# One inversion of 32x32 diagonal blocks, and branch products ordered by output half, in a hybrid decoder block

### What is the reference?

```python
# gated DeltaNet, 4 heads of 128, chunks of 64 tokens
a_strict = where(strict, einsum('bhnid,bhnjd->bhnij', k_beta, k) * decay, 0)
t_inv = triangular_solve(a_strict + eye, eye, left_side=True, lower=True)
u = t_inv @ (v * beta);  w = t_inv @ (k_beta * exp(g))
# scan over chunks: v_new = u_c - w_c @ S; o = q exp(g) S + attn v_new; S = S exp(g_last) + kd^T v_new
...
# merge, output projection, sandwich norms, MLP
merged = gate0 * (y_a @ w_br_gdn) + gate1 * (y_b @ w_br_nsa) + gate2 * (y_c @ w_br_sb)
x = x + rms_norm(merged @ w_out, g_mix_post)
h = rms_norm(x, g_ff_pre)
x = x + rms_norm(square(relu(h @ w_ff1)) @ w_ff2, g_ff_post)
```

### Which lines change?

In the delta stage the diagonal blocks are 32x32 and all eight token tiles are inverted at once, in 62 VectorE operations. ScalarE copies the blocks out, where VectorE masked and summed them; level 4 is gone, with its products, its transposes and their masks. The slices are dealt out anew: 18 follow each pair of Gram tiles (20 before), and 164 stand beside the inversion. The 18 `keep_busy` products ahead of the first pair are gone.

In attention, the delta output is turned before the last piece of gate products, and GpSimd splits two slabs of the late stage where it split one. In the late stage the branch products run by output half (three branches for columns 0 to 511, then three for the rest); the first half of `merged` is turned between them and the second between the two halves of the output product, and 18 `keep_busy` products go. The input of the MLP is `y*g_post*g_ff*r + x*g_ff`; its own norm is applied as the scale of the Relu, and `x1` is made later. 22 `keep_busy` products there become 18 and 8.

```diff
-        SOLVED = 16
+        SOLVED = 32
...
-        GROUPS, GT = 2, TB // 2
         blk_in = nc.dram_tensor("blk_in", (TB, P, GH, SOLVED), F32).ap()
-        blk_out = nc.dram_tensor("blk_out", (GROUPS, P, SOLVED, SOLVED), F32).ap()
+        blk_out = nc.dram_tensor("blk_out", (P, SOLVED, SOLVED), F32).ap()
 
         PAIRS = TB // 2
-        LV = range(4, 7)
+        LV = range(5, 7)
...
+        INVERTED, STORED = 1, 17
+        def blocks_in(eng, heads, lo, hi):
+            eng.wait_ge(blk_stored, 16 * hi)
+            for h in heads:
+                eng.dma_start(blA[32 * h + 4 * lo:32 * h + 4 * hi],
+                              blk_in[lo:hi, :, h].rearrange("t (b j) i -> (t b) j i", j=SOLVED)).then_inc(blk_loaded, 16)
+        def blocks_back(eng, c, lo, hi, landed):
+            eng.wait_ge(solved, STORED)
+            src = blk_out.rearrange("(h2 c t p b) j i -> c p (b j) t h2 i", h2=2, c=2, t=TB, p=2)
+            for p in range(2):
+                for h2 in range(2):
+                    eng.dma_start(D32[HB[c], lo:hi, 2 * h2 + p], src[c, p][:, lo:hi, h2]).then_inc(landed, 16)
...
-        FILL = {"tokB": 14, "xzB": 6, "y4B": 6, "z4B": 6, "t4B": 6, "y5B": 6, "z5B": 6, "t5B": 6, "y6B": 6, "z6B": 3} | {
-            n: 8 for n in SCAN}
-        weights = [10] * (TB - 1) + [44] + [FILL.get(n, 0.5) + (24 if (q, n) == (0, "z6B") else 0) for q in range(PAIRS) for n in PE_STEPS]
-        FIRST_SLICES = 36
+        FILL = {"tokB": 14, "xzB": 6, "y5B": 6, "z5B": 6, "t5B": 6, "y6B": 6, "z6B": 3} | {n: 8 for n in SCAN}
+        weights = [1, 17] * (PAIRS - 1) + [1, 24] + [FILL.get(n, 0.5) for q in range(PAIRS) for n in PE_STEPS]
+        BEFORE_BACK = 9 * PER_JOB
+        FIRST_SLICES, BESIDE_SOLVE, SOLVE_AT = 36, 164, POINTS.index("0tokB")
         fixed, flexible = sum(weights[:TB]), sum(weights[TB:])
-        SCALE = (SLICES - FIRST_SLICES - fixed) / flexible
+        SCALE = (SLICES - FIRST_SLICES - fixed - BESIDE_SOLVE) / flexible
         slices_after = [FIRST_SLICES + sum(weights[:i + 1]) if i < TB else
-                        FIRST_SLICES + fixed + round(sum(weights[TB:i + 1]) * SCALE) for i in range(len(weights))]
...
-            def blocks_in(g):
...
+            def blocks_stored(t):
+                pre_set(sp, "blocks", t)
+                sp.dma_start(blk_in[t], D32[:, t]).then_inc(blk_stored, 16)
             for piece in range(AHEAD_IN):
                 piece_in(piece)
-            for q in range(AHEAD_IN):
-                if q == 1:
-                    blocks_in(0)
-                if q == 2:
-                    blocks_out(0)
-                piece_out(q)
-                piece_in(q + AHEAD_IN)
-                if q == 2:
-                    blocks_in(1)
-            blocks_out(1)
+            for t in (0, 1):
+                blocks_stored(t)
+            piece_out(0)
+            piece_in(4)
+            for t in range(2, 6):
+                blocks_stored(t)
+            blocks_in(sp, range(GH), 0, 6)
+            for t in (6, 7):
+                blocks_stored(t)
+            blocks_in(sp, (0, 1), 6, 8)
+            piece_out(1)
+            piece_in(5)
+            piece_out(2)
+            piece_in(6)
+            piece_out(3)
+            piece_in(7)
+            sp.wait_ge(solved, INVERTED)
+            sp.dma_start(blk_out, R[:]).then_inc(solved, 16)
+            blocks_back(sp, 0, 0, 2, first_loaded)
+            for c in range(2):
...
-                    idle_slices(pe, slices_before("0tokA"), 18)
...
+            def diagonal(t):
+                PV.wait(act, t // 2, "a" + "AB"[t % 2])
+                for r in range(0, P, SOLVED):
+                    last = copy(D32[r:r + SOLVED, t], AC[t][r:r + SOLVED, :, r % HALF:r % HALF + SOLVED])
+                last.then_inc(pre_act, 1)
...
+            catch_up("0tokA")
+            blocks_in(act, (2, 3), 6, 8)
+            halves_to(BEFORE_BACK)
+            blocks_back(act, 1, 0, 2, first_loaded)
...
-                    PV.wait(dve, q, "a" + x)
-                    PV.done(tt(U[ab][:], AC[t][:], mask("d16"), ALU.mult))
-                    PV.wait(dve, q, "m" + x)
-                    PV.done(nc.vector.tensor_reduce(D16[:, t], U[ab][:].rearrange("p h (m i) -> p h i m", i=SOLVED), AX_X, ALU.add))
-            def solve(g):
-                if g:
-                    dve.wait_ge(out_stored, 16 * g)
+            def solve():
                 flat = R[:].rearrange("p j i -> p (j i)")
                 dstep(nc.vector.memset(flat, 0.0))
                 dstep(nc.vector.memset(flat[:, 0:SOLVED * SOLVED:SOLVED + 1], 1.0))
-                dve.wait_ge(blk_loaded, 16 * GH * (g + 1))
+                dve.wait_ge(blk_loaded, 2 * 16 * GH)
                 for j in range(SOLVED - 1):
                     n, w = j + 1, SOLVED - 1 - j
-                    prod = outer[:, 0:n, 0:w]
+                    prod = outer[:, 0:n * w].rearrange("p (n w) -> p n w", w=w)
...
-            for q in range(PAIRS - 1):
+            for q in range(PAIRS):
                 decay(q)
                 prepare(q)
-            decay(PAIRS - 1)
-            solve(0)
-            prepare(PAIRS - 1)
             for q in range(PAIRS):
-                levels_of(q, lambda: solve(1) if q == 0 else None)
+                token_major(q)
+                if q == 0:
+                    solve()
+                levels_of(q)
                 scan(q)
...
             SB.wait(pool, SU - 1, "z")
-            pool.wait_ge(ring_in[0], 16)
...
+            for i in range(2):
+                if i:
+                    UN.wait(pool, NH // 2 - 1, "out")
+                pool.wait_ge(ring_in[i], 16)
+                for j in range(SLABS):
+                    cast = nc.gpsimd.tensor_copy(late_hi[i][:, j], ring[i][:, j])
+                cast.then_inc(late_high, 1)
+                pool.wait_ge(late_high, i + 1)
+                for c in range(2 * SLABS):
+                    j, cols = c // 2, slice(256 * (c % 2), 256 * (c % 2) + 256)
+                    low = nc.gpsimd.tensor_tensor(late_lo[i][:, j, cols], ring[i][:, j, cols],
+                                                  late_hi[i][:, j, cols].bitcast(F32), ALU.subtract)
+                low.then_inc(late_low, 1)
+        def pool_late(pool):
+            pool.wait_ge(gains_in, 48)
+            nc.gpsimd.tensor_tensor(xg[:], x_own[:], g_ff[:], ALU.mult).then_inc(gains_ok, 1)
+            pool.wait_ge(gains_ok, 1)
+            nc.gpsimd.tensor_tensor(g_ff[:], g_ff[:], g_post[:], ALU.mult).then_inc(gains_ok, 1)
...
-            pe.wait_ge(gate_out, N_GATE)
-            for k in range(4):
-                last = nc.tensor.transpose(bank4(6)[:, k], o_own[:, k], ident[:])
-            last.then_inc(y_turned, 1)
+                if h == Y_TURN - 1:
+                    pe.wait_ge(gate_out, N_GATE - 1)
+                    for k in range(4):
+                        last = nc.tensor.transpose(bank4(6)[:, k], o_own[:, k], ident[:])
+                    last.then_inc(y_turned, 1)
+                if h == Y_TURN:
+                    pe_gate(pe, h)
...
+        OUT_BANK, H2_BANK = (0, 2), (3, 1)
...
-            for b in range(3):
-                pe.wait_ge(y_low, b + 1)
-                for half in range(2):
-                    product(2 * b + half, y_hi[b], y_lo[b], 2 * b + half)
-            keep_busy(PS[:, 7, 0:P], 18)
-            for half in range(2):
+            def turn_merged(half):
                 pe.wait_ge(m_ok, half + 1)
                 turn(pair(3), merged, all8[4 * half:4 * half + 4]).then_inc(m_turned, 1)
+            for half in range(2):
+                for n, b in enumerate(BRANCHES):
+                    pe.wait_ge(y_low, n + 1)
+                    product(2 * n + half, y_hi[b], y_lo[b], 3 * half + n)
+                    if (half, n) == (1, 1):
+                        turn_merged(0)
             for q in range(2):
                 pe.wait_ge(m_low, q + 1)
                 for half in range(2):
-                    product(half, m_hi, m_lo, 2 * E_OUT + 2 * q + half, 4 * q, q == 0, q == 1)
-            keep_busy(PS[:, 4, 0:P], 22)
+                    product(OUT_BANK[half], m_hi, m_lo, 2 * E_OUT + 2 * q + half, 4 * q, q == 0, q == 1)
+                if q == 0:
+                    turn_merged(1)
+            keep_busy(PS[:, 4, 0:P], 18)
             for half in range(2):
                 pe.wait_ge(h2_ok, half + 1)
-                turn(pair(1), h2, all8[4 * half:4 * half + 4]).then_inc(h2_turned, 1)
+                turn(bank4(H2_BANK[half]).rearrange("p k n -> p (k n)"), h2[:, HALVES[half]], quarter).then_inc(h2_turned, 1)
+            keep_busy(PS[:, 5, 0:P], 8)
...
-                    nc.scalar.activation(acts[s % 2][:], bank4(4 + s % 2), ACT.Relu).then_inc(relu_ok, 1)
+                    if s == 0:
+                        act.wait_ge(rms_r, 2)
+                    nc.scalar.activation(acts[s % 2][:], bank4(4 + s % 2), ACT.Relu, scale=fin[:, 7:8]).then_inc(relu_ok, 1)
...
+            def merge(half, n):
```

(112 more changed lines are left out.)

154 lines of the change are left out of this document (60 added, 94 removed).

### Where does the old version spend its time?

How to read it: one execution, slowest core, us unless ns; L and a number is a source line. 1 busy time by engine, 2 the same in 40 slices (tenths; PEclk the granted TensorE clock), 3 DMA queues, 4 the chain that set the end, 5 groups by cost and what they waited for, 6 DMA issues and landing times.

```text
span 720.1 us, 10404 instructions; the slowest of 8 cores (698.2 to 720.1 us)
## 1 busy us (share of the span) xinstructions
PE 683.4 (95%) x4275; PEld 536.4 (74%) x4275; DVE 415.6 (58%) x616; ACT 294.5 (41%) x381; POOL 155.7 (22%) x188
## 2 busy tenths in 40 slices
PE   7999999999899999999999999699998999999996
PEld 6886668887777788787888656365676787888884
DVE  4715306465996523242333568968842987787873
ACT  5512143234121211112121558546645754766661
POOL 2322222454332223133230032741300000000000
PEclk9999999999999999999999999889999887888887
DMA  7926201101123131211209786322455996999920
GB/s 238 279 78 253 84 30 34 29 30 60 66 67 88 67 100 59 60 59 60 89 4 307 248 212 194 96 58 89 126 168 149 261 355 210 279 348 344 342 106 29
DMA packets 31281, 103.62 MB, mean 144 GB/s; under 512 B 12497, under 2 KB 13185, under 8 KB 25090
## 3 DMA queue, kind: packets, MB, share of 16 engines
q1 hardware_dynamic: 31024, 102.86, 45.7%
q10 hardware_dynamic: 210, 0.09, 0.1%
HBM read 94.95 MB, written 8.00 MB: 143 GB/s over the span
## 4 chain that ended last, share of the span: by engine, by line
PE 79%; DVE 13%; ACT 3%; DMA 2%; issue 1%; SPq 0%; PEldq 0%; PEld 0%; ACTq 0%; DVEq 0%
PE PS L1865 19%; PE PS L737 16%; PE PS L260 13%; PE PS L1230 5%; PE PS L854 4%; PE PS L492 3%; DMA gate_raw<-in_w_own 2%; PE PS L1563 2%; PE PS L859 2%; PE PS L1570 1%; PE PS L1586 1%; PE PS L885 1%; PE PS L209 1%; PE PS L402 1%; PE PS L480 1%
## 5 line engine op out<-in xcount | busy, mean ns | idle before, releaser
L1851 DVE TENSOR_TENSOR late_lo<-ring,late_hi 128x2048 fp32r<-128x2048 f32 x41 | 93.6, 2291 | 22.4 <-ACT late_hi L1847 22.3
L238 POOL CAST w_hi<-w_raw 128x256 fp32r<-128x256 f32 (+1 forms) x74 | 35.1, 513 | 261.5 <-PE PS L737 146.5
L1847 ACT ACTIVATE late_hi<-ring 128x2048 fp32r<-128x2048 f32 x41 | 78.1, 1912 | 29.7 <-PE PS L1865 24.2
L737 PE MATMUL PS<-hT_lo,w_hi 128*128 128x512 f32 (+1 forms) x224 | 88.6, 396 | 0.0
L737 PE MATMUL PS<-hT_hi,w_lo 128*128 128x512 f32 (+1 forms) x224 | 88.5, 395 | 0.0
L737 PE MATMUL PS<-hT_hi,w_hi 128*128 128x512 f32 (+1 forms) x224 | 88.5, 395 | 0.0
L243 POOL TENSOR_TENSOR w_lo<-w_raw,w_hi 128x256 fp32r<-128x256 f32 (+1 forms) x74 | 78.2, 1084 | 1.9
L260 PE MATMUL PS<-hT_hi,w_hi 128*128 128x512 f32 x144 | 57.7, 401 | 1.9 <-DVE hT_lo L317 1.9
L260 PE MATMUL PS<-hT_hi,w_lo 128*128 128x512 f32 x144 | 56.2, 390 | 0.0
L260 PE MATMUL PS<-hT_lo,w_hi 128*128 128x512 f32 x144 | 56.1, 390 | 0.0
L1230 PE MATMUL PS<-gate_raw,h_own 128*128 128x512 f32 x96 | 48.8, 633 | 1.5 <-DMA gate_raw<-in_w_own 1.3
(11 more groups left out here) (347 smaller groups left out, 1382.1 us busy)
## 6 DMA issues: line engine op xcount, KB each, us to landing
ring<-in_w_own SPq DMA_DIRECT2D x42, 1024.0 KB, 8.8
gate_raw<-in_w_own SPq DMA_DIRECT2D x24, 512.0 KB, 4.7
w_raw<-in_w_ctx SPq DMA_DIRECT2D x23, 512.0 KB, 4.1
own_raw<-in_w_own SPq DMA_DIRECT2D x4, 2048.0 KB, 11.3
staged<-staging SPq DMA_DIRECT2D x12, 512.0 KB, 4.9
xin<-in_x SPq DMA_DIRECT2D x8, 512.0 KB, 6.7
svraw<-staged SPq DMA_DIRECT2D x1, 2048.0 KB, 13.2
skT<-staged SPq DMA_DIRECT2D x2, 1024.0 KB, 6.3
```

The costliest lines, as they stand in the source:

```text
L238: cast = nc.gpsimd.tensor_copy(w_hi[b][:, ks], w_raw[b][:, ks])
L737: last = nc.tensor.matmul(PS[:, 6 + half, s.start - 512 * half:512], w[b][:, k, :], r[:, k, s], start=(n == 0), stop=(n == PER_JOB - 1))
L1847: nc.scalar.activation(late_hi[i % NSPLIT][:], ring[i % NRAW][:], ACT.Copy).then_inc(late_high, 1)
L1851: nc.vector.tensor_tensor(late_lo[i % NSPLIT][:], ring[i % NRAW][:], late_hi[i % NSPLIT][:].bitcast(F32), ALU.subtract).then_inc(late_low, 1)
```

### How long did it take before?

| what | before |
|---|---|
| time, median of 3 runs | 724.31 us (721.49 to 725.07) |
| time of the profiled execution | 721.89 us |
| span of its slowest core | 720.1 us |
| PE busy / DVE / ACT / POOL | 683.4 / 415.6 / 294.5 / 155.7 us |
| 170 to 440 us (delta): PE busy, granted clock | 262.1 of 270 us, 1.00 |
| 557 to 578 us (branch products): PE busy, granted clock, DMA | 19.3 of 21 us, 0.84, 267 GB/s |
| 578 to 599 us (merge, output product): granted clock, DMA | 0.81, 350 to 359 GB/s |
| 607 to 680 us (MLP): PE busy, granted clock | all 73 us, 0.79 to 0.81 |
| spans of the cores | 698.2 to 720.1 us, at mean clocks of 0.990 to 0.945 |

### What happened to the run time?

Change in run time: -1.2%.

The changed kernel takes 715.1 us (median of 4 runs), the kernel before 724.5 us: a ratio of 0.9877 (95% interval 0.985 to 0.9904), 1.2% faster, where 3.2% was forecast. The time lies outside the range of 692 to 711 us.

A forecast was written before the change was run, and what follows sets the result against it. The prediction took TensorE to bound the slowest core, busy for 683.4 of 720.1 us. From 724.3 us it took 18 us (delta stage) and 5 us (late stage), giving 701 us, range 692 to 711.

The forecast's parts named there:

- 18 us in the delta stage: Delta stage: level-4 work, unused products and Gram-tile waits taken out were to save 18 us together.
- 5 us in the late stage: Late stage: the y_lo wait and the branch-to-output gap, less 1.5 us for ring waits, were to save 5 us together.
- TensorE sets the time in the delta stage: Delta stage, slowest core: TensorE busy for 262 of 270 us at a granted clock of 1.00.
- the level-4 products and transposes: Delta stage: half of each row of small joining products and paired transposes goes, 5.0, 3.2 and 2.7 us.
- the unused products: Delta stage, ahead of the first pair: 18 products go, some 4 us at full clock.
- the wait for the Gram tiles: Delta stage: of 4.9 us waiting for VectorE, 3 come back, since VectorE loses two operations in each tile.
- 164 slices at 0.4 us cover 65 us of the inversion: Delta stage: 164 slices of staged projections at 0.4 us cover 65 us, beside an inversion of less than 40.
- the inversion takes 22 us, and less than 40 with its DRAM trips: Delta stage: 62 operations of roughly 0.35 us take about 22 us, with DRAM trips less than 40.
- 7.0 us between the branch and the output products shrink to 3: Late stage: two transposes and one copy and subtraction stay, about 3 of 7.0 us, so 4 come back.
- waits on the weights: Late stage: weights arrive about as fast as TensorE uses them, so 1.5 us was taken off for ring waits.
- the 2.3 us wait for the low part of the delta output goes: Late stage: the 2.3 us wait for y_lo goes.
- The clock as the strongest way to a slower kernel: Denser delta and attention stages could bring the 0.8 clock 150 us earlier, costing over 30 us, ending at 731 us.

### Why was the prediction wrong?

The main cause of the measured 1.2% is TensorE's granted clock in the MLP, of which the sum had no term. Before, four of the eight cores ran the MLP at 0.79 to 0.81 of full speed and took 105 to 106 us for it; after the change all eight ran it at 1.00 and took 94 to 95 us. Neither of the two gains that were forecast, 18 us in the delta stage and 5 us in the late stage, reached the end, so that the kernel came out faster at all, as forecast, is luck.

The two halves of the change were also run alone, on one chip, where the kernel before itself went from 712.7 to 723.6 us within half an hour. While it took 723.6 us, with a pair of cores at a mean clock of 0.94 to 0.96 in all of its 19 runs, the late part alone took 713.3 us (two runs; of two more, one took 721.9 us with one pair at 0.95), and the delta part alone 720.6 us with every core at the low clock. So it is the late part that makes the low clock rare; it does not rule it out. While the kernel before ran at full clock, at 712.7 us, the late part alone took 715.5 us and the delta part alone 709.2 us, and two runs of the kernel before at full clock, 712.9 and 713.9 us, stand beside 712.4 us of the changed kernel in the same group. So in work and waits the whole change is worth about nothing, and where the low clock comes it was worth 0.7 and 1.2%.

Point by point:

- **That TensorE sets the time in the delta stage** was right before the change, and the forecast work went: the level-4 products and transposes and the unused products. The three groups of small products and transposes that level 4 used fell by 9.7 us (from 10.0, 6.5 and 5.5 us to 5.9, 3.6 and 2.8), where 10.9 was forecast, the unused products by 4.2 (4 forecast), and the wait for the Gram tiles by 4.2, from 4.9 to 0.7 us (3 forecast).
- **That 164 slices at 0.4 us cover 65 us of the inversion** is the step that failed in the delta stage. 0.4 us is the duration of one product in the profile, and products overlap: ScalarE's copies of one job of 24 slices come 5.44 us apart, so a slice costs 0.227 us, and 164 of them cover 37 us. The Trainium skill, "Perfetto Trace Analysis", section Identifying the Most-Contended Engine, calls matmul busy time no good measure of how close a kernel is to roofline, because pipelined instructions look smaller in the trace. In this trace they look larger, 0.39 us long and 0.227 us apart.
- **That the inversion takes 22 us, and less than 40 with its DRAM trips** was low too. Its 62 operations took 28.4 us (218.8 to 247.2 us), and from VectorE's last Gram operation at 207.3 us to the first use of the blocks at 255.2 us went 48 us, 11 more than the slices cover. Part is GpSimd's: an operation of 255 elements took 0.42 us alone and 0.84 us beside GpSimd's split of a weight piece.
- **So the new wait**: ScalarE stood in its own order in front of the copies until it could issue loads of the inverted blocks, and TensorE stood 10.5 us for the copy, then ran at half clock until 258 us. With ScalarE's loads put after two more jobs the stand went, TensorE waited up to 5.6 us for the blocks instead, and the delta stage shrank by 1 to 4.5 us. With 19 of the 31 steps of the inversion left out it took 225 us, where the kernel before takes 237.6 and the changed one 236: 12 of the 18 us forecast were there, and the inversion's chain ate 11.
- **That 7.0 us between the branch and the output products shrink to 3** went further than forecast, to 0.4 us, partly because the first half of `merged` is now turned among the branch products, and was given back at once: the branch and output products themselves waited 8.1 us for the low parts of the weight slabs (1.5 us had been put down for waits on the weights), and the first steps of the MLP 2.7 us. From the first branch to the first MLP product it was 45.4 us on a core at full clock before and 47.1 us after, and the MLP 90.8 and 93.9 us.
- **That the 2.3 us wait for the low part of the delta output goes** was right; a wait of 1.3 us on ScalarE's queue ahead of the first branch product stands in its place.
- **The clock as the strongest way to a slower kernel** had an effect of the right kind and the wrong sign: it was told as something that denser work could bring down, and the kernel had it already in its base, on half of its cores. In the profile before, the MLP took 105 to 106 us on those and 91 to 94 us on the others, 11 to 15 us less; the sum had no term for it.

What in the late part keeps the clock up is open. It is not the time that TensorE stands ahead of the MLP: from the first branch product to the first MLP product it stood 8.1 of 47.1 us with the change (core 4), and with nothing but the 18 unused products taken out of the kernel before 8.0 of 48.6 us (core 4), where the MLP still ran at 0.81. What stays different in these traces is where it stands, for the low parts of the slabs among the branch and output products, and 2.5 to 3 us of waits in the first 25 us of the MLP, of which the kernel before has none. Neither was tried alone.

### What carries over to other kernels?

Cost filler by the distance from one product to the next and not by the duration of one: here they differ by 1.7, and the cover planned as 65 us was 37 us. Before a sum is made, split the time of the kernel before by core and granted clock: if cores of one program differ by 22 us, a change to the waits can move the time through the clock alone. Only runs of both kernels in the same group, or cores at the same clock, tell that from work saved, as here the kernel before alone moved by 11 us within half an hour on one chip. A wait put into an engine's own order, here ScalarE's for the inverted blocks, holds up every copy behind it; put two jobs later it freed 1 to 4.5 us.

### What did the runs show of the hardware?

- TensorE's granted clock has a third level beside full and half: 0.81, held through the MLP. It comes to pairs of cores (0 and 1, 2 and 3, ...) and not always to the same ones, and on one chip the kernel before went from 4 of 208 core records under a mean of 0.96 to 61 of 80 between groups of runs. The Trainium skill, "TensorE: Matmul & The Clock Gate", section Seeing it yourself, tells of a peak-current limiter that takes a die of four cores to 13/16 while the load lasts. By the level, 0.81, the trace agrees; by the cores it doesn't: in the profile before, cores 0, 1, 6 and 7 were at 0.79 to 0.81 in the MLP while cores 2 and 4, of the same two dies, were at 1.00.
- After TensorE had stood 10.5 us its clock was 0.50 (250 to 255 us), and its products took 0.63 us instead of 0.39 us until 258 us.
- VectorE operations with two inputs in SBUF took longer beside GpSimd operations: 0.84 us instead of 0.42, 4.44 instead of 2.29, and the addition of two SBUF tiles in the merge 2.16 instead of 0.69 us. The factor is not fixed: the addition and the split of a slab ended 0.5 and 2.2 us after the GpSimd product they had met, about their own length, as if they had waited for its end. The operation just ahead of the addition, with one input in PSUM, took its usual 0.68 us inside the same GpSimd product. With the two GpSimd products of the late stage cut to 8 columns, the addition and the split were back at 0.69 and 2.29 us. The Trainium skill, "GPSIMD Engine Reference", section Specifications, names contention of GpSimd with VectorE instructions with two SBUF inputs; the trace agrees.
